# Order of eight value and key heads in a hybrid decoder layer, with the state update behind each key head

## What was changed

The heads come as v0 v1 k0 v2 k1 v3 k2 k3. A head is turned between the two units of the next one or behind it; the state of head 0 is taken between the two units of the sixth, that of head 1 behind the seventh, those of heads 2 and 3 in the query panel after its units 1 and 4. The turns of values and keys have one pair of semaphores in place of two. The loads of the mixer norm (148 KB) and the pool weights (256 KB), which stood behind the stores of all four states in the GpSimd queue, stand behind those of the first. VectorE's order of work follows.

```diff
+HEADS = ["v0", "v1", "k0", "v2", "k1", "v3", "k2", "k3"]
+KV_AT = [(1, 4), (2, 5)] + [(n, n + 1) for n in range(6, 18, 2)]
+U_HEAD = {_name: _units for _name, _units in zip(HEADS, KV_AT)}
+U_KV = [U_HEAD[_kind + str(_h)] for _kind in "vk" for _h in range(H)]
...
                 pool.dma_start(outs["c_p"][h], st_p[:, h % 2, :]).then_inc(c_out[h % 2], 16)
                 pool.dma_start(outs["c_s"][h], st_s[:, h % 2, :]).then_inc(c_out[h % 2], 16)
-
-            pool.wait_ge(int_ready, 1)
-            pool.wait_ge(m_out, 16)
-            pool.dma_start(n_bc[:, :], ins["mlstm_norm"].partition_broadcast(NQ)).then_inc(nbc_in, 16)
-            pool.dma_start(wp[:, :, :], ins["w_pool"]).then_inc(wp_in, 16)
+                if h == 0:
+                    pool.wait_ge(int_ready, 1)
+                    pool.wait_ge(m_out, 16)
+                    pool.dma_start(n_bc[:, :], ins["mlstm_norm"].partition_broadcast(NQ)).then_inc(nbc_in, 16)
+                    pool.dma_start(wp[:, :, :], ins["w_pool"]).then_inc(wp_in, 16)
...
-            def kv(i):
+            def kv(i, between=None):
                 pe.wait_ge(kv_out, i - 1)
-                for v in range(2):
-                    still(U_KV[i][v], halves_of(i), a_hi, a_lo, 8 * v, v == 0, v == 1)
+                still(KV_AT[i][0], halves_of(i), a_hi, a_lo, 0, True, False)
+                if between is not None:
+                    between()
+                still(KV_AT[i][1], halves_of(i), a_hi, a_lo, 8, False, True)
...
-            kv(4)
-            values_by_token(2)
-            kv(5)
-            values_by_token(3)
+            kv(4, lambda: by_token(2))
             pe.wait_ge(g_cols, 5)
             to_all(7, int_row, bc_out)
-            kv(6)
-            keys_by_token(0)
-            kv(7)
-            state(0)
-            keys_by_token(1)
-
-            def q_hook(h):
-                state(h)
-                if h + 1 < H:
-                    keys_by_token(h + 1)
-
+            kv(5, lambda: state(0))
+            by_token(3)
+            kv(6, lambda: by_token(4))
+            state(1)
+            kv(7, lambda: by_token(5))
+            by_token(6)
             pe.wait_ge(kv_out, 7)
             panel(U_Q, [(ps[0:NQ, 2, :], Q0, T)], a_hi, a_lo,
-                  {1: lambda: q_hook(1), 4: lambda: q_hook(2), 7: lambda: q_hook(3)})
+                  {1: lambda: state(2), 2: lambda: by_token(7), 4: lambda: state(3)})
...
-            past(U_KV[6][1])
+            past(KV_AT[4][0])
             key_tok(0)
-            past(U_KV[7][1])
+            past(KV_AT[5][0])
             stage(0)
+            past(KV_AT[5][1])
+            value_tok(2)
+            past(KV_AT[6][0])
             key_tok(1)
...
+            past(KV_AT[6][1])
+            stage(1)
+            past(KV_AT[7][0])
+            value_tok(3)
+            past(KV_AT[7][1])
+            key_tok(2)
             past(U_Q + 1)
-            stage(1)
-            key_tok(2)
+            stage(2)
+            past(U_Q + 2)
+            key_tok(3)
             past(U_Q + 4)
-            stage(2)
-            key_tok(3)
-            past(U_Q + 7)
             stage(3)
```

More of the change, by code:

```diff
@@ L66 @@
 U_GATE = [0, 3]
-U_KV = [(1, 4), (2, 5)] + [(n, n + 1) for n in range(6, 18, 2)]
-U_Q = U_KV[-1][1] + 1
+HEADS = ["v0", "v1", "k0", "v2", "k1", "v3", "k2", "k3"]
+KV_AT = [(1, 4), (2, 5)] + [(n, n + 1) for n in range(6, 18, 2)]
+U_HEAD = {_name: _units for _name, _units in zip(HEADS, KV_AT)}
+U_KV = [U_HEAD[_kind + str(_h)] for _kind in "vk" for _h in range(H)]
+U_Q = KV_AT[-1][1] + 1
 U_O = U_Q + 8
@@ L123 @@
 KV_SLOTS = [S_LATE, S_LATE + 1]
-U_EARLY = U_KV[-1][1] + 1 + SP + RAW + len(KV_SLOTS)
+U_EARLY = KV_AT[-1][1] + 1 + SP + RAW + len(KV_SLOTS)
 U_MORE = [U_MV + 4 * _q + SP + RAW + EARLY - 1 for _q in range(MORE // 2)]
@@ L392, in build @@
         int_ready = sem("int_ready")
-        kv_out, v_tr, v_done, k_tr, k_done = sem("kv_out"), sem("v_tr"), sem("v_done"), sem("k_tr"), sem("k_done")
+        kv_out, tok_tr, tok_done = sem("kv_out"), sem("tok_tr"), sem("tok_done")
         state_done, staged, c_out = sem("state_done"), sem("staged"), [sem("c_out0"), sem("c_out1")]
@@ L483, in _ @@
                 elif n == U_EARLY:
-                    sp.wait_ge(used, U_KV[-1][1] + 1)
+                    sp.wait_ge(used, KV_AT[-1][1] + 1)
                 elif n in U_MORE:
@@ L674, in kv @@
             def kv(i):
[L676 to L680, removed]
+                ready(KV_AT[i][1] + 1)
+                h = int(HEADS[i][1])
+                if HEADS[i][0] == "v":
+                    if h >= 2:
+                        act.wait_ge(tok_tr, HEADS.index(f"v{h - 2}") + 1)
+                    dst = z[:, h % 2, :]
                 else:
-                    dst = k_t[:, i - H, :]
+                    dst = k_t[:, h, :]
                 nc.scalar.activation(two(dst), pair(i), ACT.Copy).then_inc(kv_out, 1)
@@ L701, in _ @@
             nc.scalar.activation(f_row[:, SMP:T], a_row[:, SMP:T], ACT.Exp, bias=neg_row[:, NQ - 1:NQ]).then_inc(rows_ready, 1)
-            for i in range(3, 6):
-                kv(i)
+            kv(3)
+            kv(4)
             act.wait_ge(bc_out, 2)
             nc.scalar.activation(bc_int[:, :, :], heads(ps[:, 7, 0:H * NQ], NQ), ACT.Copy).then_inc(int_ready, 1)
+            kv(5)
             act.wait_ge(f_arg, 4)
@@ L708, in _ @@
             nc.scalar.activation(d_s[:, :, :], d_s[:, :, :], ACT.Exp).then_inc(f_fun, 1)
-            for i in range(6, 8):
-                kv(i)
+            kv(6)
+            kv(7)
             def panel_out(n, u, bank, tokens):
@@ L715, in panel_out @@
                 nc.scalar.activation(z[0:tokens, n, 0:GW], ps[0:tokens, bank, :], ACT.Copy).then_inc(z_ready, 1)
-            act.wait_ge(v_tr, H)
+            act.wait_ge(tok_tr, HEADS.index("v3") + 1)
             panel_out(0, U_Q, 2, NQ)
@@ L976, in _ @@
                     gates(k, k % 8 == 7)
-                    pe.wait_ge(lo_ready, U_KV[0][v] + 1)
-                    m = still_block(U_KV[0][v], k % 8, halves_of(0), a_hi, a_lo, k, k == 0, k == KD - 1)
+                    pe.wait_ge(lo_ready, KV_AT[0][v] + 1)
+                    m = still_block(KV_AT[0][v], k % 8, halves_of(0), a_hi, a_lo, k, k == 0, k == KD - 1)
                 m.then_inc(used, 1)
-                still(U_KV[1][v], halves_of(1), a_hi, a_lo, 8 * v, v == 0, v == 1)
+                still(KV_AT[1][v], halves_of(1), a_hi, a_lo, 8 * v, v == 0, v == 1)
             pe.wait_ge(cst_in, 16)
@@ L984, in _, with by_token @@
             nc.tensor.matmul(ps[:, 7, 0:TH], ones(), sq_sum[:, TH:T], start=True, stop=True).then_inc(ssq, 1)
-            def kv(i):
+            def kv(i, between=None):
                 pe.wait_ge(kv_out, i - 1)
-                for v in range(2):
-                    still(U_KV[i][v], halves_of(i), a_hi, a_lo, 8 * v, v == 0, v == 1)
[L991 to L994, removed]
+                still(KV_AT[i][0], halves_of(i), a_hi, a_lo, 0, True, False)
+                if between is not None:
+                    between()
+                still(KV_AT[i][1], halves_of(i), a_hi, a_lo, 8, False, True)
+            def by_token(i):
+                kind, h = HEADS[i][0], int(HEADS[i][1])
+                pe.wait_ge(kv_out, i + 1)
+                if i:
+                    pe.wait_ge(tok_done, 2 * i)
                 else:
                     pe.wait_ge(gate_read, 1)
+                src = z[:, h % 2, :] if kind == "v" else k_t[:, h, :]
                 for t in range(CH):
[L998 to L1009, removed]
+                    turn(ps[:, 0, P * t:P * t + P], src[:, P * t:P * t + P], P)
+                turn(ps[0:NT, 1, 0:P], src[:, SMP:T], P).then_inc(tok_tr, 1)
             def state(h):
-                pe.wait_ge(k_done, 2 * h + 2)
+                pe.wait_ge(tok_done, 2 * HEADS.index(f"k{h}") + 2)
                 if h:
@@ L1026, in _ @@
             m.then_inc(rs_tr, 1)
-            values_by_token(0)
-            kv(3)
-            values_by_token(1)
+            by_token(0)
+            kv(3, lambda: by_token(1))
             pe.wait_ge(rows_ready, 4)
@@ L1074, in q_turn @@
             def q_turn():
-                pe.wait_ge(k_done, 2 * H)
+                pe.wait_ge(tok_done, 2 * len(HEADS))
                 turn_panel(0, 0, NQ, 1, panel_tr)
@@ L1386, in _ @@
             dve.wait_ge(gate_read, 1)
-            past(U_KV[1][1])
+            past(KV_AT[1][1])
             invert(rs_b[:, :], 1)
@@ L1414, in _ @@
             tt(m_row[:, :], b_row[:, :], top_row[:, :], ALU.add).then_inc(tops, 1)
-            past(U_KV[2][1])
+            past(KV_AT[2][1])
             dve.wait_ge(rs_tr, 1)
@@ L1429, in value_tok @@
             def value_tok(h):
-                dve.wait_ge(v_tr, h + 1)
-                tt(v_tok[:, :, h, 0:P], heads(ps[:, 0, :], P), rs_tile.broadcast_to([P, CH, P]), ALU.mult).then_inc(v_done, 1)
-                ts(v_smp[:, h, 0:P], ps[0:NT, 1, 0:P], rs_smp, None, ALU.mult).then_inc(v_done, 1)
```

(33 more changed lines are left out.)

## The program it belongs to

```python
z = hn @ w_in
a_u, a_v, b_x, c_q, c_k, c_v, c_o, d_b, d_c, d_x = [z[..., j * gw:(j + 1) * gw] for j in range(10)]
...
s = jnp.einsum('nthd,nshd->ntsh', qc, kc) * dmat
num = jnp.einsum('ntsh,nshd->nthd', s, vc) + inter[..., None] * jnp.einsum('nthd,nhed->nthe', qc, c)
...
decay = jnp.exp(b[:, -1] + m - m_new)
wts = jnp.exp(b[:, -1:, :] - b + ic - m_new[:, None, :])
c_new = decay[..., None, None] * c + jnp.einsum('nsh,nshe,nshd->nhed', wts, vc, kc)
n_new = decay[..., None] * nv + jnp.einsum('nsh,nshd->nhd', wts, kc)
...
y_c = (jax.nn.sigmoid(c_o) * h_c.reshape(nb, t, gw) * mlstm_norm)
y_b = jnp.einsum('ntgc,gce->ntge', heads(pooled), w_pool).reshape(nb, t, gw) * pool_scale
```

## Where the time went without the edit

| | us |
|---|---|
| time, median of 3 (lowest, highest) | 782.76 (781.64, 853.24) |
| the profiled execution, its own time | 779.82 |
| span of its slowest core | 778.0 |
| TensorE (PE) busy | 739.1 (95%) |
| VectorE (DVE) busy | 635.5 (82%) |
| ScalarE (ACT) busy | 528.3 (68%) |
| GpSimd (POOL) busy | 277.1 (36%) |
| HBM read | 221.95 MB, 287 GB/s over the span |

### Profiler output for the unedited kernel

The page is one execution under the profiler, slowest core; times in us unless marked ns, Lnnn a source line. Parts: engine busy times, 40 slices in busy tenths (PEclk is TensorE's granted clock), DMA queues, the critical chain, the costliest instruction groups (busy, mean ns, idle before and its releaser), DMA issues.

```text
span 778.0 us, 10431 instructions; the slowest of 8 cores (773.5 to 778.0 us)
## 1 busy us (share of the span) xinstructions
PE 739.1 (95%) x3861; PEld 520.6 (67%) x3861; DVE 635.5 (82%) x677; ACT 528.3 (68%) x651; POOL 277.1 (36%) x240
## 2 busy tenths in 40 slices
PE   3999999999999979999999899999999999999885
PEld 3999998675676546977656566666666666666643
DVE  3968434858976899676499899999999999998876
ACT  4945132648757887465488688878888888877675
POOL 1000001100401000100018777595957759593841
PEclk9999999999999999999799999999999999999999
DMA  8962323999999999987899999999999999999993
GB/s 241 330 222 62 103 82 107 208 301 337 332 300 332 322 335 336 334 303 246 285 326 333 321 337 328 341 334 328 336 324 338 325 343 329 337 337 312 317 342 117
DMA packets 62330, 224.12 MB, mean 288 GB/s; under 512 B 7547, under 2 KB 7625, under 8 KB 61744
## 3 DMA queue, kind: packets, MB, share of 16 engines
q1 hardware_dynamic: 59920, 216.91, 85.5%
q0 software_dynamic: 2208, 6.48, 3.0%
q10 hardware_dynamic: 152, 0.07, 0.1%
HBM read 221.95 MB, written 1.48 MB: 287 GB/s over the span
## 4 chain that ended last, share of the span: by engine, by line
PE 75%; DMA 11%; DVE 6%; ACT 3%; POOL 3%; issue 2%; SPq 0%; ACTq 0%; POOLq 0%; DVEq 0%
PE ps L942 41%; PE ps L924 15%; PE ps L1299 12%; DMA early_raw<-in_wall 5%; DVE w_lo L1345 3%; DMA mv_t<-in_wall 2%; PE ps L955 2%; ACT w_hi L646 2%; DMA w_raw<-in_wall 2%; DMA m_raw<-in_mem 2%; PE ps L966 1%; DVE m_lo L1638 1%; POOL st_out L597 1%; PE ps L1260 1%; PE ps L1088 0%
## 5 line engine op out<-in xcount | busy, mean ns | idle before, releaser
L1345 DVE TENSOR_TENSOR w_lo<-w_raw,w_hi 128x1024 fp32r<-128x1024 f32 (+1 forms) x136 | 177.9, 1340 | 57.0 <-ACT w_hi L646 56.1
L646 ACT ACTIVATE w_hi<-w_raw 128x1024 fp32r<-128x1024 f32 (+2 forms) x138 | 143.1, 1048 | 94.4 <-PE ps L924 41.3
L1345 DVE TENSOR_TENSOR w_lo<-early_raw,w_hi 128x1024 fp32r<-128x1024 f32 (+1 forms) x136 | 175.5, 1326 | 20.1 <-ACT w_hi L646 18.7
L646 ACT ACTIVATE w_hi<-early_raw 128x1024 fp32r<-128x1024 f32 (+1 forms) x136 | 140.9, 1048 | 43.3 <-PE ps L942 31.4
L942 PE MATMUL ps<-w_hi,c_hi 128*74 128x512 f32 (+1 forms) x368 | 144.8, 393 | 4.7 <-DVE w_lo L1345 4.5
L942 PE MATMUL ps<-w_hi,c_lo 128*74 128x512 f32 (+1 forms) x368 | 143.7, 390 | 0.0
L942 PE MATMUL ps<-w_lo,c_hi 128*74 128x512 f32 (+1 forms) x368 | 143.4, 390 | 0.0
L1345 DVE TENSOR_TENSOR w_lo<-more_raw,w_hi 128x1024 fp32r<-128x1024 f32 (+1 forms) x77 | 105.4, 1401 | 2.7 <-ACT w_hi L646 1.9
L646 ACT ACTIVATE w_hi<-more_raw 128x1024 fp32r<-128x1024 f32 (+1 forms) x77 | 79.6, 1039 | 21.3 <-PE ps L942 10.4
L942 PE MATMUL ps<-w_hi,a_all 128*74 128x512 f32 (+4 forms) x288 | 91.0, 397 | 0.5 <-DVE w_lo L1345 0.5
L924 PE MATMUL ps<-a_all,w_hi 128*128 128x260 f32 x512 | 84.9, 289 | 1.5 <-DVE w_lo L1345 1.5
(11 more groups left out here) (341 smaller groups left out, 1203.5 us busy)
## 6 DMA issues: line engine op xcount, KB each, us to landing
w_raw<-in_wall SPq DMA_DIRECT2D x134, 512.0 KB, 17.4
early_raw<-in_wall SPq DMA_DIRECT2D x130, 512.0 KB, 18.6
more_raw<-in_wall SPq DMA_DIRECT2D x70, 512.0 KB, 18.1
mk_t<-in_wall SPq DMA_DIRECT2D x16, 512.0 KB, 18.1
mv_t<-in_wall SPq DMA_DIRECT2D x16, 512.0 KB, 18.7
prob_raw<-in_wall SPq DMA_DIRECT2D x9, 512.0 KB, 18.5
kc<-in_wall SPq DMA_DIRECT2D x8, 512.0 KB, 17.2
vc<-in_wall SPq DMA_DIRECT2D x7, 512.0 KB, 18.2
```

The source lines that it names most:

```text
L646: nc.scalar.activation(dst, src, ACT.Copy).then_inc(hi_ready, 1)
L1345: tt(w_lo[:, n % SP, 0:w], raw_of(n), w_hi[:, n % SP, 0:w], ALU.subtract).then_inc(lo_ready, 1)
```

## Expected

TensorE was taken to bound the kernel where the change acts; moved work sums to 0 on its path, new idle stays within some tenths, and earlier weights return at most about 1 us, giving 781.5 us, range 778 to 785.

## Measured

The edit cost 1.0% of the run time.

The changed kernel takes 790.8 us (median of 7, lowest 790.18) where the kernel before takes 781.84 us (median of 7, lowest 781.45) on the same chip. The ratio is 1.0105, with a 95% interval of 1.0087 to 1.0122: slower by 1.05%, or 8.2 us (0.0105 x 781.84). The ratio is that of the means of the undisturbed executions (790.52 and 782.32 us): in three of the seven of the changed kernel and one of the seven of the kernel before, cores of a die ran at a lower clock and the time was above 800 us.

What follows compares the result with a forecast made beforehand.

Steps and rivals of the forecast that it cites:

- Each new wait (a state for its keys scaled by VectorE, a turn for ScalarE's copy) has a unit of 5.7 us or two panel units between it and its source: Last heads and query panel: sources come early enough, VectorE working 3.21 of 10 us, for no new idle above some tenths.
- no new idle time above some tenths: Last heads and query panel: the moved states and turns add at most some tenths of a us of TensorE idle time.
- The clock: TensorE in the last heads and query panel: granted clock given as 1.00, with no cost for a lower one.
- On TensorE's path the sum is 0: Heads end about 3.2 us later, the query panel is about 3.2 us shorter; no matmul is taken away.
- Waits "of some tenths": States waiting for keys scaled by VectorE, turns for ScalarE's copy: no new idle time above some tenths expected.
- The gain of up to 1 us from earlier loads and stores: About 0.66 MB moves to where DMA is busy 0.16; weights land earlier, returning at most about 1 us.
- The way named as the strongest to slower: The 8 extra ring tiles open 3.2 us later and DMA, at share 1.00 from 160 to 250 us, never recovers: about 786 us.

## Looking back

### Why the prediction was wrong

The prediction was 781.5 us (778 to 785), no measurable change or a slight gain. The changed kernel takes 790.8 us where the kernel before takes 781.84, slower by 1.05% (8.2 us).

The main cause is one new wait. The change moves the turn of head v1 (its transposition on TensorE into token order) from behind the second unit of the fourth head to between its two units. The PSUM banks that it writes are free only when VectorE has scaled head v0 out of them, and VectorE does that behind its long chain of gate rows. TensorE stands still for 4.9 us on every core, and its granted clock falls from 1.00 to 0.50 for some us, which costs another 1.7 to 3.0 us, by core. With that turn alone put back, and all else of the change kept, the kernel took 788.82 us where the kernel before took 788.34 on the same chip, ratio 1.0007 (0.9995 to 1.002). With that turn alone moved in the kernel before, it took 794.57 us against the same 788.34, ratio 1.0079 (1.006 to 1.0098).

- **The step that failed: "Each new wait (a state for its keys scaled by VectorE, a turn for ScalarE's copy) has a unit of 5.7 us or two panel units between it and its source".** For a turn it names ScalarE's copy alone. The wait that cost the time is for another source: VectorE's reading of the turn before it out of the same banks. VectorE was judged by its share (3.21 of 10 us) in the last heads, from 120 to 130 us, but the turn of v1 stands near 70 us, where VectorE is busy 4.90 of 5 us. The trace of before had the number: VectorE finished v0 at 74.51 us, and the turn of v1 began at 75.40. Moved up by one unit of 5.75 us with 0.9 us of room, it waits for 4.9 us, and this is the wait that the trace of the changed kernel shows. So "no new idle time above some tenths" missed by 4.9 us at one place.
- **The clock had no term in the sum.** The prediction took the clock of before, 1.00. Behind the 4.9 us wait, on the slowest core, the next 48 matmuls took 7.94 us where 5.74 is the rule, and the turn itself 1.30 us in place of 0.55: 2.95 us more in all. With the turn put 3.6 us later the wait was 1.25 us and the clock stayed at 1.00. The Trainium skill's page "TensorE: Matmul & The Clock Gate" (section "Part 1: The HAM clock gate (the "warmup" mystery)") says that the throttled state is the default and activity releases it, with 1.2 and 2.4 GHz as its levels. The traces here agree: 0.50 behind the long wait, 1.00 again from 80 us on with TensorE busy all the while.
- **"On TensorE's path the sum is 0" held for the moved work.** With the turn back in place, the heads with two states and one more turn ahead of their end finished 3.5 us later and the rest up to the memory rows' load was 2.9 us shorter. The 0.6 us left are for the most part the two waits of the next point, and the time of that kernel does not differ measurably from the kernel before.
- **Waits "of some tenths" came true for the two states in the query panel.** Those of heads 2 and 3 took 1.13 and 1.16 us in place of 0.89, 0.5 us in all by the trace.
- **The gain of up to 1 us from earlier loads and stores did not show.** The kernel with the turn back carries them, and by its interval it is at most 0.4 us faster than the kernel before; the 0.5 us of the states is in this figure. What a gain hidden behind them would be was not separated.
- **The way named as the strongest to slower was the wrong one.** It had the extra ring tiles open 3.2 us later and a time of 786 us, a ratio of 1.005. In the kernel with the turn back the heads end 3.5 us later and the tiles open with their end, and its ratio is at most 1.002. The time did end on the slow side, and by another mechanism.

On the slowest core the trace gives 4.86 us for the wait, 2.95 for the low clock and 0.51 for the states, 8.3 in all, where 8.2 (6.8 to 9.5) were measured. The other cores pay less for the clock, down to 1.7 us; why it differs between cores with the same wait was not tried.

### What to carry to other kernels

Before an instruction is moved up on the engine that sets the time, read from the trace when each of its sources ended and when it began: the difference is its room. What it is moved beyond that came back here as a wait of that length, 4.9 us for 5.75 us moved and 1.25 us for 3.6 us less, and the longer of the two also cost clock. Do this for each moved instruction at its own place in time, since a helper engine with 3.21 of 10 us busy in one stretch can be full in another where it works through a long chain of small rows. A turn through shared PSUM banks waits for the reader of the turn before it, not only for its own input.

### What the runs showed of the hardware

The cost of a wait on TensorE was more than the wait: 4.9 us idle brought the granted clock down to 0.50 in the trace, and on the slowest core the clock then stayed there for several us with TensorE busy, 20 matmuls from 76 to 80 us in place of 40. A wait of 1.25 us at nearly the same place left it at 1.00 on all 8 cores. The price of the low clock was not the same behind equal waits of 4.9 us: it ran from 1.7 to 3.0 us over the cores of the changed kernel, and likewise where the turn alone was moved.
